# Adding the two halves of each sum of squares on VectorE ahead of the product with ones

**Profile.** The page is one execution under the profiler, slowest core; times in us unless marked ns, Lnnn a source line. Parts: engine busy times, 40 slices in busy tenths (PEclk is TensorE's granted clock), DMA queues, the critical chain, the costliest instruction groups (busy, mean ns, idle before and its releaser), DMA issues.

```text
span 2555.3 us, 39644 instructions
## 1 busy us (share of the span) xinstructions
PE 2506.0 (98%) x14500; PEld 2143.8 (84%) x14500; DVE 1824.0 (71%) x2346; ACT 1185.2 (46%) x1454; POOL 17.5 (1%) x52
## 2 busy tenths in 40 slices
PE   5999999999999999999999999999999999999998
PEld 1677888888888888888888888888888888888887
DVE  3478988997556655688685665676788668875886
ACT  2355444544444444554444554445544444444444
POOL 0000000000000000000000000000000000000000
PEclk7999999999999999999999999999999999999999
DMA  9989978787565665566555555665555655555554
GB/s 389 397 339 341 369 269 306 240 303 272 189 188 184 193 205 175 170 208 197 184 166 173 165 174 189 190 184 193 182 184 186 197 176 186 197 192 186 182 170 126
DMA packets 159038, 556.63 MB, mean 218 GB/s; under 512 B 16577, under 2 KB 22721, under 8 KB 158929
## 3 DMA queue, kind: packets, MB, share of 16 engines
q1 hardware_dynamic: 157600, 551.94, 64.0%
q0 software_dynamic: 1328, 3.21, 0.5%
HBM read 552.47 MB, written 2.10 MB: 217 GB/s over the span
## 4 chain that ended last, share of the span: by engine, by line
PE 89%; DVE 5%; DMA 3%; ACT 1%; issue 1%; SPq 0%; DVEq 0%; ACTq 0%
PE ps L596 54%; PE ps L603 27%; DMA ride<-in_w_ada 3%; PE ps L593 2%; DVE split L1301 1%; PE pm L624 1%; PE ps L600 1%; ACT split L948 1%; DVE acc_ada L1361 0%; PE pm L643 0%; PE pm L745 0%; DVE x_t L1467 0%; DVE val L1312 0%; DVE h_s L1670 0%; DVE low L1311 0%
## 5 line engine op out<-in xcount | busy, mean ns | idle before, releaser
L1301 DVE TENSOR_TENSOR split<-raw,split 128x1024 fp32r<-128x1024 f32 (+1 forms) x864 | 1030.8, 1204 | 615.7 <-ACT split L948 611.1
L948 ACT ACTIVATE split<-raw 128x1024 fp32r<-128x1024 f32 (+1 forms) x864 | 896.6, 1043 | 1107.1 <-PE ps L603 1023.5
L596 PE MATMUL ps<-h_s,split 128*128 128x512 f32 x3880 | 1229.1, 398 | 6.7 <-DVE h_s L1445 3.4
L603 PEld LDWEIGHTS ps<-h_s,split 128*128 128x128 f32 x3880 | 731.0, 188 | 173.1
L603 PE MATMUL ps<-h_s,split 128*128 128x256 f32 x3880 | 764.2, 278 | 0.0
L596 PE MATMUL ps<-mid_s,split 128*128 128x512 f32 x2336 | 734.8, 396 | 0.5 <-DVE split L1301 0.4
L596 PEld LDWEIGHTS ps<-h_s,split 128*128 128x128 f32 x3880 | 594.2, 189 | 19.5 <-issue 13.7
L603 PEld LDWEIGHTS ps<-mid_s,split 128*128 128x128 f32 x2336 | 438.8, 188 | 103.7
L603 PE MATMUL ps<-mid_s,split 128*128 128x256 f32 x2336 | 458.9, 278 | 0.0
L596 PEld LDWEIGHTS ps<-mid_s,split 128*128 128x128 f32 x2336 | 355.6, 189 | 2.0 <-DVE split L1301 0.9
L955 ACT ACTIVATE low<-ps 128x512 f32<-128x512 f32 x246 | 142.7, 580 | 0.0
(11 more groups left out here) (273 smaller groups left out, 1246.3 us busy)
## 6 DMA issues: line engine op xcount, KB each, us to landing
raw<-in_w_in SPq DMA_DIRECT2D x224, 512.0 KB, 3.5
raw<-in_w_ffn_down SPq DMA_DIRECT2D x128, 512.0 KB, 4.2
ride<-in_w_ada SPq DMA_DIRECT2D x44, 1024.0 KB, 10.5
raw<-in_w_ffn_gate SPq DMA_DIRECT2D x88, 512.0 KB, 3.5
raw<-in_w_ffn_up SPq DMA_DIRECT2D x88, 512.0 KB, 4.1
raw<-in_w_ffn_a SPq DMA_DIRECT2D x88, 512.0 KB, 4.0
raw<-in_w_ffn_b SPq DMA_DIRECT2D x88, 512.0 KB, 4.4
raw<-in_w_out SPq DMA_DIRECT2D x64, 512.0 KB, 4.5
```

Source lines behind the costliest of these rows:

```text
L596: pe.matmul(ps[:, s, b, :], split[:, slot, k, 0, b * P:(b + 1) * P], acts[:, k0 + k, :, :].rearrange("p h t -> p (h t)"), start=start, sto ...
L603: mm = pe.matmul(ps[:, s, b, 0:T], split[:, slot, k, 1, b * P:(b + 1) * P], acts[:, k0 + k, 0, :], start=False, stop=stop)
L948: act.activation(split[:, c, 0:kt, 0, :], raw[:, CHUNKS * s + c, 0:kt, :], ACT.Copy).then_inc(hi_ready, 1)
L1301: dve.tensor_tensor(split[:, c, 0:kt, 1, :], raw[:, CHUNKS * s + c, 0:kt, :], split[:, c, 0:kt, 0, :].bitcast(F32), ALU.subtract).then_inc ...
```

**Timings so far.**

| | before |
| --- | --- |
| time, median of 3 runs | 2557.22 us (2556.76 to 2559.91) |
| span of the profiled execution | 2555.3 us |
| TensorE busy | 2506.0 us (98%) |
| VectorE busy | 1824.0 us (71%) |
| ScalarE busy | 1185.2 us (46%) |
| chain that ended last | PE 89%, DVE 5%, DMA 3%, ACT 1% |
| DMA | 556.63 MB, mean 218 GB/s |

**Reference program.**

```python
def rmsnorm(x, g):
    xf = x.astype(jnp.float32)
    y = xf * lax.rsqrt(jnp.mean(xf * xf, axis=-1, keepdims=True) + EPS)
    return (y * g.astype(jnp.float32)).astype(x.dtype)

def second_block(...):
        h = rmsnorm_2(x, attn_norm_w[l])
        proj = h @ w_in[l]
        rq, rk, rv, rg, mq, mk, mv, g_ret, g_moba = jnp.split(proj, split_at, axis=-1)
        ...
        o_ret = retention(rq, rk, rv)
        o_ret = o_ret * lax.rsqrt(jnp.mean(o_ret * o_ret, axis=-1, keepdims=True) + EPS)
        o_ret = o_ret.reshape(B, S, RET_WIDTH).astype(x.dtype) * ret_norm_w[l]
        o_ret = jax.nn.silu(rg) * o_ret
        ...
        x = x + merged @ w_out[l]
        h2 = rmsnorm_2(x, ffn_norm_w[l])
        ...
    return rmsnorm_2(x, final_norm_w)
```

**Change tried.** VectorE adds the second half of a sum of squares to the first half in one more instruction (128 x 256), and TensorE multiplies only the first half with ones. This is done for the five norms over 2048 features, for the extra sum of `ssq_gf`, and for the four retention heads. Each fold signals a new semaphore, on which TensorE waits in place of the old one. For the norms the fold follows the last `add_squares`, which is the eighth addition, or in a closing the seventh, since TensorE takes in the last pair there by itself. For the retention, TensorE takes the sum of head `h` after slab 25 + 2h, and VectorE folds in the turn of the same number, behind the conversion of its last chunk (c == 3).

```diff
-    SSQ_BEFORE = (0, 8, 15, 23, 31)
+    SSQ_BEFORE = (0, 8, 15, 23, 31, 38)
...
         def sum_squares(n):
-            pe.wait_ge(ssq_added, SSQ_BEFORE[n] + OUT_SLABS)
             if n == 2:
-                pe.wait_ge(gf_added, OUT_SLABS)
-                pe.matmul(pm[1][:, T:2 * T], ones[:, :], ssq_gf[:, 0, :], start=True, stop=False)
-                pe.matmul(pm[1][:, T:2 * T], ones[:, :], ssq_gf[:, 1, :], start=False, stop=True)
-            pe.matmul(pm[1][:, 0:T], ones[:, :], ssq[:, 0, :], start=True, stop=False)
-            pe.matmul(pm[1][:, 0:T], ones[:, :], ssq[:, 1, :], start=False, stop=True).then_inc(ssq_summed, 1)
+                pe.wait_ge(gf_folded, 1)
+                pe.matmul(pm[1][:, T:2 * T], ones[:, :], ssq_gf[:, 0, :], start=True, stop=True)
+            pe.wait_ge(ssq_folded, n + 1)
+            pe.matmul(pm[1][:, 0:T], ones[:, :], ssq[:, 0, :], start=True, stop=True).then_inc(ssq_summed, 1)
...
         def closing(S, s, acts, kt, n, turn):
...
-            pe.wait_ge(ssq_added, SSQ_BEFORE[n] + OUT_SLABS - 1)
-            for k in range(2):
-                for b, tokens in halves:
-                    pe.matmul(pm[1][:, b:b + 1], ssq[:, k, tokens], ones[:, 0:1], start=(k == 0 and b == 0), stop=False)
+            pe.wait_ge(ssq_folded, n + 1)
+            for b, tokens in halves:
+                pe.matmul(pm[1][:, b:b + 1], ssq[:, 0, tokens], ones[:, 0:1], start=(b == 0), stop=False)
...
         def ret_sum(h):
-            pe.wait_ge(ret_squared, h + 1)
+            pe.wait_ge(ret_folded, h + 1)
             if h >= 1:
                 pe.wait_ge(ret_var, h)
-            pe.matmul(pm[2][:, 0:T], ones[:, :], val[:, 0, 0, :], start=True, stop=False)
-            pe.matmul(pm[2][:, 0:T], ones[:, :], val[:, 0, 1, :], start=False, stop=True).then_inc(ret_summed, 1)
+            pe.matmul(pm[2][:, 0:T], ones[:, :], val[:, 0, 0, :], start=True, stop=True).then_inc(ret_summed, 1)
...
         def add_squares(n, j):
...
+            if SSQ_BEFORE[n] + j + 1 == SSQ_BEFORE[n + 1]:
+                dve.wait_ge(ssq_added, SSQ_BEFORE[n + 1])
+                dve.tensor_tensor(ssq[:, 0, :], ssq[:, 0, :], ssq[:, 1, :], ALU.add).then_inc(ssq_folded, 1)
...
         def add_gf_squares(j):
...
+            if j == OUT_SLABS - 1:
+                dve.wait_ge(gf_added, OUT_SLABS)
+                dve.tensor_tensor(ssq_gf[:, 0, :], ssq_gf[:, 0, :], ssq_gf[:, 1, :], ALU.add).then_inc(gf_folded, 1)
...
+        def ret_fold(h):
+            dve.wait_ge(ret_squared, h + 1)
+            dve.tensor_tensor(val[:, 0, 0, :], val[:, 0, 0, :], val[:, 0, 1, :], ALU.add).then_inc(ret_folded, 1)
...
         def second_mid(q):
...
                 if 24 <= q <= 30 and q % 2 == 0 and c == 0:
                     ret_decay((q - 24) // 2)
+                if 25 <= q <= 31 and q % 2 == 1 and c == 3:
+                    ret_fold((q - 25) // 2)
```

More of the change, by code:

```diff
@@ L337, in build @@
     ssq_added = sem("ssq_added")
+    ssq_folded = sem("ssq_folded")
+    gf_folded = sem("gf_folded")
+    ret_folded = sem("ret_folded")
     gf_squared = sem("gf_squared")
```

**Outcome.** Run time stayed within half a per cent, up by 0.34%.

The changed kernel takes 2566.14 us (median of 5 runs, 2564.77 to 2567.17) against 2557.22 us: 8.9 us more. The ratio is 1.0034, with a 95% interval from 1.0023 to 1.0045. The profiled execution has a span of 2563.8 us against 2555.3, 8.5 us more, so the two traces hold nearly all of the difference.

The account below looks back on a forecast made before the run. TensorE, 98% busy, was taken to bound nearly the whole span. Retention loses 3 x 1.4 + 2.7 = 6.9 us, norms and closings save 1.1: about 6 us slower, 2563.2 us, between 2560.3 and 2566.5.

Parts of the forecast that it names:

- TensorE's lost time goes one for one into the end: Nearly the whole span: TensorE is 98% busy, and its time moves one for one into the end, also between slabs.
- The first three heads at 1.4 us each: Retention sums of three heads: 1.8 us waiting for conversion and fold, less 0.44 saved, 1.4 us net loss each.
- The last head at 2.7 us: Last retention head, no scores in between: sum delayed 3.1 us, less 0.44 saved, 2.7 us lost.
- The gain of 1.1 us in the norms: Norms and closings: 1.1 us saved in all, 0.9 of it from two products before the second block's first norm.
- The other 0.2 us of that gain: Closings: half of the 0.95 us of narrow products goes, but most hides under the square still to come.
- the fold was said to cancel the product it saves: Sum before the second block's feed-forward, right behind VectorE's last addition: fold of about 0.4 us cancels the saved product.
- The way to the other side: Folds come out early enough for TensorE not to wait, all removed products count, about 2553 us; faster given 0.04.

**Why the prediction was right, and what it missed.**

The main cause is the one forecast: in the four retention heads, VectorE's fold stands behind the conversion of a slot that comes free only when TensorE has finished the slab, so TensorE, which bounds this stretch, waits for conversion and fold at each of the four sums. Its waits for the fold are 7.3 us in the trace, none of which was there before, and the stretch of the four heads became 8.1 us longer, out of 8.5 us between the two profiled executions. With the fold moved ahead of that conversion, and all else kept, the kernel took 2556.88 us instead of 2566.14, no different from the 2557.22 before.

Step by step:

- That TensorE's lost time goes one for one into the end: right. Behind the last head the changed kernel was 8.3 us later than the one before, and it was still 8.3 us later at its last slab, a thousand microseconds on.
- The first three heads at 1.4 us each, from the end of the conversion, an addition of about 0.4 us and one product of 0.44 saved: measured 1.32 each. The fold took 0.42 us.
- The last head at 2.7 us, made up of the delay of its sum less the product saved: mis-sized. It cost 4.13. The wait itself is about as forecast, but behind the 2.80 us in which TensorE did nothing the granted clock was 0.50 for about three microseconds. With that wait filled by six products that nobody reads, the clock stayed at 1.00 and the head cost 2.64 us. So the mechanism's own price was right, and 1.5 us of clock were left out. The Trainium skill ("TensorE: Matmul & The Clock Gate", What's actually happening) says that the gate sets TensorE's clock by how busy it has recently been, at 1.2 GHz when idle and 2.4 GHz when busy; this trace agrees, with 0.50 behind the long wait and 1.00 behind the waits of 1.49 us.
- The gain of 1.1 us in the norms, 0.9 of it from two products fewer before the second block's first norm: wrong. That stretch became 0.2 us longer. The forecast counted both products as time won and put the two folds there at nothing. TensorE did not wait there before, but VectorE's next conversion was done only some 0.7 us ahead of the product that needs it. The folds pushed the conversions from 1114.29 to 1115.22, the second sum stood 0.61 us behind the first where one product takes 0.44, and TensorE then waited 0.53 us for the first conversion. With the folds of the norms and closings alone the kernel took 2557.89 us, a ratio of 1.0003 (0.9993 to 1.0013).
- The other 0.2 us of that gain, counted for the closings: not borne out. The last closing was 0.1 us quicker up to its last products. In the one between the blocks the fold pushed VectorE's residual and with it ScalarE's squares back; TensorE waited 0.5 us for them, and its last products there began 0.2 us later.
- Before the second block's feed-forward the fold was said to cancel the product it saves: right. TensorE's wait for VectorE's last addition grew from 0.49 to 0.94 us, and one product of 0.44 went.
- The way to the other side, folds early enough that every removed product counts, about 2553 us: not reached even with the retention's folds early. The heads then gained 1.4 us in the trace, about 0.43 in each of the first three and 0.15 in the last, and the norms gained nothing.

The sum gave 5.8 us, rounded to 6; the traces differ by 8.5, the medians by 8.9. The two errors, 1.4 us at the last head and 1.5 us between a gain of 1.1 and a loss of 0.4 outside the heads, both point to slower, and the first three heads took back 0.2. That put the time at 2566.14 where 2563.2 was expected, 0.4 us within the end of the range: it was the width of the range, and not a reason given for it, that took in the clock and the norm.

**What to carry to other kernels.**

Before an operation is moved from the busiest engine to another, look where in the other engine's order it lands: behind an instruction that waits for the busiest engine itself, a 0.4 us addition holds that engine for the whole chain, here ScalarE's and VectorE's conversion of 2.3 us as well. One place earlier in the same program order it cost TensorE 0.2 us of waiting in four heads. And a removed product counts only as far as the engine that takes over the work has time to spare; ahead of the second block's first norm VectorE had some 0.7 us, its two folds held it up by 0.93, and the work taken over came back as a wait.

**What the hardware showed that was not expected.**

In the trace of the changed kernel TensorE's granted clock fell from 1.00 to 0.50 toward the end of a single wait of 2.80 us, behind a stretch in which it was busy, and stayed there for about three microseconds; behind three waits of 1.49 us, some 27 us apart, it stayed at 1.00. The products behind the long wait then ran at about half speed (the sum's two records took 1.22 us, where before one product's two took 0.59), which added 1.5 us to the 2.64 that the head costs with the wait filled and the clock at 1.00.

From which length a wait drops the clock can't be read from these runs. In the closing between the blocks the kernel before has 0.50 as well, from about 352.5 to 359.3 us, beginning in the second of two waits of 1.08 and 1.73 us that have 0.71 us of products between them. In the last closing the same pause of 1.01 us ahead of the last products was followed by 1.00 in the trace with the earlier fold and by 0.50 in that of the changed kernel. And the fall at the 2.80 us is seen in one execution.
